# Two passes in place of three for the last 64 rows of a down projection

### Which function is being tuned?

```python
D_FF = 2752

def swiglu(x, w_gate, w_up, w_down):
    return (jax.nn.silu(x @ w_gate) * (x @ w_up)) @ w_down

def hybrid_layer(h, p_i, ...):
    h = h + 0.5 * swiglu(rmsnorm(h, ffn1_norm), ffn1_w_gate, ffn1_w_up, ffn1_w_down)
    ...   # recurrent and windowed attention branches, merged and added to h
    h = h + 0.5 * swiglu(rmsnorm(h, ffn2_norm), ffn2_w_gate, ffn2_w_up, ffn2_w_down)
    h = h + jax.nn.sigmoid(rmsnorm(h, ple_norm) @ ple_gate_w) * (p_i @ ple_proj_w)
    return h
```

### What was edited?

The last weight tile no longer holds rows 2624 to 2751. Both of its halves are loaded with the same 64 rows, 2688 to 2751. After the split the lower half (partitions 0 to 63) holds their low part and the upper half their high part, both in `wgt_hi`. The high part of the values stands on both halves; the low part on the upper half, with zeros below. High values times this tile give two of the three products in one pass, low values times it the third. The block comes by three loads in place of one, and is split by a cast and two subtracts. The turn of the last chunk has six transposes in place of four; the last pair puts features 128 to 191 on partitions 0 to 63 over what the pair before wrote there.

```diff
@@ -167,7 +167,7 @@
         silc = sb("silc", [P, 48])
         small = sb("small", [P, 352])
         lnc = W[:, 13136:13136 + 2 * DEPTH * 2 * KT]
-        yh_pad, yl_pad = xh[0:P // 2, 5, T:2 * T], xl[0:P // 2, 5, T:2 * T]
+        yl_pad = xl[0:P // 2, 5, T:2 * T]
 
         ident = cst[:, C_ID:C_ID + P]
         U = X[:, 2:4, :]
@@ -274,17 +274,17 @@
         def bank_of(key):
             return psum[:, unit(key)["bank"], :]
 
-        def ask_block(source):
-
-            s, block = len(split_blocks), fetch(source)
+        def ask_block(source, parts=()):
+
+            s, block = len(split_blocks), fetch(source, parts)
             block["release"] = (split_done, s + 1)
             split_blocks.append({"block": block, "release": None})
             asked.append(s)
 
-        def take_block(pe, source):
+        def take_block(pe, source, parts=()):
 
             if not asked:
-                ask_block(source)
+                ask_block(source, parts)
             s = asked.pop(0)
             block = split_blocks[s]["block"]
             assert block["shape"] == source.shape
@@ -292,12 +292,12 @@
             pe.wait_ge(split_done.sem, split_done.at(s + 1))
             return view(wgt_hi), view(wgt_lo), s
 
-        def fetch(source):
+        def fetch(source, parts=()):
 
             n, shape = len(blocks), source.shape
             slot = n % RING
-            raw_in[slot].sent += 16
-            blocks.append({"index": n, "source": source, "shape": shape, "size": int(np.prod(shape[1:])), "slot": slot,
+            raw_in[slot].sent += 16 * max(1, len(parts))
+            blocks.append({"index": n, "source": source, "parts": parts, "shape": shape, "size": int(np.prod(shape[1:])), "slot": slot,
                            "landed": raw_in[slot].sent, "release": None})
             return blocks[n]
 
@@ -417,13 +417,13 @@
 
             return t[:, kt * T:(kt + 1) * T] if kt < 16 else x[:, kt - 16, T:2 * T]
 
-        def ff_parts(t, x, m):
+        def ff_parts(t, x, m, half=P // 2):
 
             if m < 8:
                 return [(t[:, 2 * m * T:2 * (m + 1) * T], slice(0, P), slice(0, 2 * T))]
             if m < 10:
                 return [(x[:, 2 * m - 16:2 * m - 14, T:2 * T], slice(0, P), slice(0, 2 * T))]
-            return [(x[:, 4, T:2 * T], slice(0, P), slice(0, T)), (x[P // 2:, 5, T:2 * T], slice(P // 2, P), slice(T, 2 * T))]
+            return [(x[:, 4, T:2 * T], slice(0, P), slice(0, T)), (x[half:, 5, T:2 * T], slice(half, P), slice(T, 2 * T))]
 
         def qk_tile(g):
             return 4 * (0, 2, 1, 3)[g // 2] + 2 * (g % 2)
@@ -496,7 +496,7 @@
                 close_unit(key, ins)
 
             def tokens_by_features(name, kts, col0, ncols, tts, oh, ol, owner, mkblock, split_k=None, after=None, ready=None, mid=None,
-                                   each=None, chunks=None, order=None, late=None):
+                                   each=None, chunks=None, order=None, late=None, parts=None):
 
 
 
@@ -504,7 +504,9 @@
                 outs = {}
                 for b, (c, i) in enumerate(order or [(c, i) for c in range(ncols // BANK) for i in range(len(split_k))]):
                     k0, kn_ = split_k[i]
-                    wh, wl, n = take_block(pe, mkblock(k0, kn_, col0 + (chunks[c] if chunks else c) * BANK, BANK))
+                    stacked = parts and k0 + kn_ == kts
+                    wh, wl, n = take_block(pe, mkblock(k0, kn_, col0 + (chunks[c] if chunks else c) * BANK, BANK),
+                                           parts(c) if stacked else ())
                     for tt in tts:
                         if k0 == 0:
                             outs[c, tt] = open_unit(pe, (name, c, tt), owner)
@@ -514,8 +516,12 @@
                                 pe.wait_ge(out_of(ready(kt)), emptied(ready(kt)))
                             if late and kt == c == 0 and tt == tts[-1]:
                                 pe.wait_ge(out_of(late), emptied(late))
-                            ins = mm3(outs[c, tt], oh(kt, tt), ol(kt, tt), wh[:, k, :], wl[:, k, :],
-                                      kt == 0, kt == kts - 1)
+                            if stacked and kt == kts - 1:
+                                mm(outs[c, tt], oh(kt, tt), wh[:, k, :], False, False)
+                                ins = mm(outs[c, tt], ol(kt, tt), wh[:, k, :], False, True)
+                            else:
+                                ins = mm3(outs[c, tt], oh(kt, tt), ol(kt, tt), wh[:, k, :], wl[:, k, :],
+                                          kt == 0, kt == kts - 1)
                         if kt == kts - 1:
                             close_unit((name, c, tt), ins)
                         if mid and b == 0 and tt == tts[0]:
@@ -813,9 +819,16 @@
             def turn_hidden(n, c):
 
                 pe.wait_ge(out_of(("fu", n, c, 1)), emptied(("fu", n, c, 1)))
-                for m in range(2 if c < FF_CHUNKS - 1 else 1):
-                    cols = (2 * m * P, 2 * m * P + P) if c < FF_CHUNKS - 1 else (0, FF_LAST - P)
-                    transposes(("fT", n, 2 * c + m), "dve", [f_tok[c % 2][:, tt, lo:lo + P] for lo in cols for tt in range(TT)])
+                if c < FF_CHUNKS - 1:
+                    for m in range(2):
+                        transposes(("fT", n, 2 * c + m), "dve", [f_tok[c % 2][:, tt, lo:lo + P] for lo in (2 * m * P, 2 * m * P + P) for tt in range(TT)])
+                    return
+                key = ("fT", n, 2 * c)
+                o = open_unit(pe, key, "dve")
+                for at, lo, hi in ((0, 0, P), (T, FF_LAST - P, FF_LAST), (T, P, FF_LAST)):
+                    for tt in range(TT):
+                        ins = pe.transpose(o[0:hi - lo, at + tt * P:at + (tt + 1) * P], f_tok[c % 2][:, tt, lo:hi], ident)
+                close_unit(key, ins)
 
             def feed_forward(n, ready, mid=None, after=None):
 
@@ -862,9 +875,15 @@
                     if b == len(split_k) + 1:
                         after()
 
+                def last_rows(c):
+
+                    w = down[now["layer"] - 1][:, c * BANK:(c + 1) * BANK]
+                    k0 = (FF_TILES - 2) * P
+                    return ((slice(0, P), 0, w[k0:k0 + P]), (slice(0, P // 2), 1, w[D_FF - P // 2:D_FF]), (slice(P // 2, P), 1, w[D_FF - P // 2:D_FF]))
+
                 op = lambda t, x: lambda kt, tt: ff_at(t, x, kt)[:, tt * P:(tt + 1) * P]
                 tokens_by_features(("fd", n), FF_TILES, 0, D, range(2), op(yh, xh), op(yl, xl), "dve", rows, split_k, after=between,
-                                   ready=lambda kt: ("fT", n, min(kt // 2, 10)))
+                                   ready=lambda kt: ("fT", n, min(kt // 2, 10)), parts=last_rows)
 
             def next_layer(i, b):
 
@@ -1330,7 +1349,7 @@
 
                 act.wait_ge(psum_full.sem, filled(("fT", n, m)))
                 o = bank_of(("fT", n, m))
-                for dst, parts, cols in ff_parts(yh, xh, m):
+                for dst, parts, cols in ff_parts(yh, xh, m, 0):
                     x = o[parts, cols]
                     ins = act_(dst, x if len(dst.shape) == 2 else x.rearrange("p (j t) -> p j t", j=2))
                 ins.then_inc(act_part.sem, act_part.up())
@@ -1585,6 +1604,14 @@
                         sig, val = split_blocks[s - RING]["release"]
                         dve.wait_ge(sig.sem, sig.at(val))
                     r = raw[:, b["slot"], :size]
+                    if b["parts"]:
+                        one, two, half = slice(0, size // 2), slice(size // 2, size), slice(0, P // 2)
+                        v.tensor_copy(wgt_hi[:, s % RING, :size], r).then_inc(high_done.sem, high_done.up())
+                        dve.wait_ge(high_done.sem, high_done.now())
+                        v.tensor_tensor(wgt_lo[:, s % RING, one], r[:, one], wgt_hi[:, s % RING, one], ALU.subtract)
+                        v.tensor_tensor(wgt_hi[half, s % RING, two], r[half, two], wgt_hi[half, s % RING, two],
+                                        ALU.subtract).then_inc(split_done.sem, split_done.up())
+                        continue
                     v.tensor_copy(wgt_hi[:, s % RING, :size], r).then_inc(high_done.sem, high_done.up())
                     dve.wait_ge(high_done.sem, high_done.now())
                     v.tensor_tensor(wgt_lo[:, s % RING, :size], r, wgt_hi[:, s % RING, :size], ALU.subtract).then_inc(split_done.sem, split_done.up())
@@ -1968,7 +1995,6 @@
             v.memset(small[:, 322:323], 0.0).then_inc(tab_free.sem, tab_free.up())
             add_and_norm(range(2), lambda c, tt: ("ny", c, tt), ("gate", 1, 2, 0, 1), lambda: keep_up(("ny", 0, 1), 3))
             low_pairs("h1m", columns_of(1, 3))
-            v.memset(yh_pad.bitcast(F32), 0.0)
             v.memset(yl_pad.bitcast(F32), 0.0)
             v.memset(ones, 1.0)
             mlp(1, range(2))
@@ -2411,7 +2437,10 @@
                 dst = raw[:, b["slot"], :b["size"]]
                 if len(b["shape"]) == 3:
```

(5 more changed lines are left out.)

### Where does the old version spend its time?

One profiled execution on the slowest core, in us unless ns is written; L12 is line 12 of the kernel. 1 busy time (PEld: TensorE's weight loads), 2 busy tenths in 40 slices (PEclk: granted clock), 3 DMA queues, 4 the chain that ended last, 5 costly groups with the idle time before them and its releaser, 6 DMA issues.

```text
span 2698.6 us, 32512 instructions
## 1 busy us (share of the span) xinstructions
PE 2645.8 (98%) x13532; PEld 2144.1 (79%) x13532; DVE 1881.5 (70%) x2095; ACT 609.6 (23%) x1286; POOL 113.7 (4%) x90
## 2 busy tenths in 40 slices
PE   6999999999999999999999999999999999999999
PEld 3878778777777875899788888788888888878887
DVE  4566657755346558888876778787687677878766
ACT  2211111310211137212110332420021023342001
POOL 0000000000000012200000001010000000100000
PEclk8999999999999999999999999999999999999999
DMA  7432424344444543555555545355465554444653
GB/s 265 140 110 94 156 94 127 119 139 142 156 156 140 183 97 70 172 190 194 172 179 172 172 141 179 118 181 176 166 207 183 176 174 162 141 140 145 204 177 121
DMA packets 251618, 420.39 MB, mean 156 GB/s; under 512 B 35136, under 2 KB 92928, under 8 KB 251472
## 3 DMA queue, kind: packets, MB, share of 16 engines
q1 hardware_dynamic: 247968, 410.09, 46.3%
q0 software_dynamic: 2272, 5.07, 0.6%
q10 hardware_dynamic: 1232, 3.15, 0.3%
HBM read 417.22 MB, written 1.05 MB: 155 GB/s over the span
## 4 chain that ended last, share of the span: by engine, by line
PE 91%; DVE 4%; ACT 2%; issue 1%; DMA 1%; POOL 0%; ACTq 0%; DVEq 0%
PE psum L480 88%; PE psum L494 3%; DVE wgt_lo L1590 1%; DMA raw<-ada_w 1%; DVE wgt_hi L1588 1%; DVE psum L1920 0%; ACT n_prob_b L1090 0%; PE psum L753 0%; ACT xh L1090 0%; ACT L1090 0%; ACT W L1090 0%; DVE n_probT L1931 0%; DVE xl L1611 0%; DMA cst<-consts 0%; ACT psum L1090 0%
## 5 line engine op out<-in xcount | busy, mean ns | idle before, releaser
L1590 DVE TENSOR_TENSOR wgt_lo<-raw,wgt_hi 128x2048 fp32r<-128x2048 f32 (+2 forms) x344 | 771.7, 2243 | 11.8
L480 PE MATMUL psum<-wgt_hi,xh 128*128 128x512 f32 (+2 forms) x1840 | 707.7, 385 | 2.0 <-DVE xl L1599 1.4
L480 PE MATMUL psum<-wgt_hi,xl 128*128 128x512 f32 (+2 forms) x1840 | 699.9, 380 | 0.0
L480 PE MATMUL psum<-wgt_lo,xh 128*128 128x512 f32 (+2 forms) x1840 | 699.4, 380 | 0.0
L1588 DVE CAST wgt_hi<-raw 128x2048 fp32r<-128x2048 f32 (+2 forms) x344 | 411.7, 1197 | 278.1 <-PE psum L480 122.1
L480 PEld LDWEIGHTS psum<-wgt_hi,xh 128*128 128x128 f32 x1840 | 348.4, 189 | 76.6 <-issue 12.9
L480 PEld LDWEIGHTS psum<-wgt_hi,xl 128*128 128x128 f32 x1840 | 348.3, 189 | 66.9
L480 PEld LDWEIGHTS psum<-wgt_lo,xh 128*128 128x128 f32 x1840 | 348.6, 189 | 63.7
L480 PE MATMUL psum<-wgt_hi,yh 128*128 128x512 f32 x928 | 365.9, 394 | 1.5 <-DVE wgt_lo L1590 1.0
L480 PE MATMUL psum<-wgt_hi,yl 128*128 128x512 f32 x928 | 361.6, 390 | 0.0
L480 PE MATMUL psum<-wgt_lo,yh 128*128 128x512 f32 x928 | 361.4, 389 | 0.0
(11 more groups left out here) (217 smaller groups left out, 2074.9 us busy)
## 6 DMA issues: line engine op xcount, KB each, us to landing
raw<-mlp_w SPq DMA_DIRECT2D x64, 1024.0 KB, 5.3
raw<-w_in SPq DMA_DIRECT2D x60, 1024.0 KB, 5.0
raw<-ada_w SPq DMA_DIRECT2D x48, 1024.0 KB, 7.3
raw<-ffn_w_gate SPq DMA_DIRECT2D x40, 1024.0 KB, 5.1
raw<-ffn_w_up SPq DMA_DIRECT2D x40, 1024.0 KB, 5.1
raw<-ffn_w_down SPq DMA_DIRECT2D x40, 1024.0 KB, 5.0
raw<-ret_w_in SPq DMA_DIRECT2D x24, 1024.0 KB, 5.3
raw<-nat_w_in SPq DMA_DIRECT2D x12, 1024.0 KB, 6.2
```

The source lines that it names most:

```text
L480: return pe.matmul(o, l, r, start=start_, stop=stop, skip_group_check=True)
L1590: v.tensor_tensor(wgt_lo[:, s % RING, :size], r, wgt_hi[:, s % RING, :size], ALU.subtract).then_inc(split_done.sem, split_done.up())
```

### How long did it take before?

| | |
|---|---|
| median of 3 runs | 2701.78 us (2701.16 to 2702.18) |
| profiled execution | 2700.22 us, span 2698.6 us |
| TensorE busy | 2645.8 us, 98% of the span |
| VectorE busy | 1881.5 us, 70% |
| ScalarE busy | 609.6 us, 23% |
| mean granted TensorE clock | 0.993 of full speed |
| cast of a weight block (high part) on VectorE | mean 1197 ns, 344 times, three shapes |
| load queue (q1) | 410.09 MB, 46.3% of the DMA engines' time |
| HBM read | 417.22 MB, 155 GB/s |

### Did it help?

About level: a run takes 0.19% less time than it did.

| | before | after |
|---|---|---|
| median | 2702.03 us (14 runs, 2701.16 to 2704.09) | 2696.69 us (14 runs, 2694.39 to 2700.36) |
| profiled execution, its span | 2700.22 us, 2698.6 us | 2696.05 us, 2694.2 us |
| TensorE busy | 2645.8 us | 2640.6 us |
| VectorE busy | 1881.5 us | 1881.6 us |
| mean granted clock | 0.993 | 0.994 |

The ratio is 0.9981, with a 95% interval of 0.9974 to 0.9988.

The account below looks back on a forecast made before the run. TensorE, busy 98% of the span, was taken to bound the kernel: 3.6 us of products out and 0.7 us of transposes in make 2.9 us less, 2701.8 to 2698.9 us. The range was 2697.0 to 2701.5 us.

Parts of the forecast that it names:

- A product costs its step, not its recorded duration: Last weight tile, four down projections: 16 products fewer at 0.226 us each, not 0.39 us, so 3.6 us off TensorE.
- Eight transposes more: Turns of the last hidden features: six transposes for four, 8 more at 0.09 us, so 0.7 us come back.
- No new wait from three loads or the longer split: Last weight block: three loads replace one of 512 KB in 3.3 us, VectorE has room; no wait for loads expected.
- The split of the last block: VectorE, last half block: about 1.8 us of splitting, with two subtracts of 512 columns replacing one of 1.23 us.
- the ten products: TensorE's work left on the last half block: 10 products, 2.3 us, beside about 1.8 us of splitting.
- The way to a slower kernel, eight waits of 1 us: Loads or split land the last block late in eight places: about 2707 us; slower by more than 0.2%, chance 0.06.
- its range: Whole kernel: forecast time between 2697.0 and 2701.5 us; within 0.2% has a chance of 0.88.
- its sum: Whole kernel: products out less transposes in, 2.9 us less, from 2701.8 to 2698.9 us.

Follow-up runs that it names:

- second comparison: The changed kernel measured once more, unaltered, against the kernel before: 2696.93 us beside 2701.66 us, ratio 0.9983.

### Why was the prediction right in direction and short by 2.4 us?

**The main cause.** The kernel is faster because TensorE, busy 98% of the span, gives out 16 products fewer, one of three on the last weight tile of each down projection. In the trace of the changed kernel the four down projections are 0.69, 0.68, 0.76 and 0.71 us shorter, 2.84 us in all, and a second profile of it gives the same 2.84 us: 3.6 us of products gone, 0.76 us of transposes added. With the pass dropped from the kernel before, and nothing else changed, they shrank by 3.63 us; with a third pass put into the changed kernel they were 0.76 us longer than before, and the kernel took 2703.4 us beside 2701.7 us for the kernel before and 2696.9 us for the changed one.

**A product costs its step, not its recorded duration: right.** The forecast took 0.226 us for each, from start to start, and not the 0.39 us that the profile records for one. Leaving out 16 products shortened the trace by 3.63 us when they were spread over four projections, 3.63 us when all stood in the last one and 3.61 us when all stood in the first, which is 0.227 us each. The Trainium skill, in "TensorE: Matmul & The Clock Gate", section "Wait — 56ns, not 53.3ns?", has 215.7 ns from start to start for 512 columns at full clock. This trace has 227 ns for these fp32r products, each with stationary values of its own, so the measurement decides.

**Eight transposes more: right.** They were put at 0.09 us each, 0.7 us; two more in a turn took 0.21 us (0.57 us for six, 0.36 us for four), and the run with the third pass shows 0.76 us for all eight.

**No new wait from three loads or the longer split: right.** The small loads land in 2.7 and 3.0 us beside 3.3 us before, the subtracts take 0.14 us more than the one they replace, and TensorE's wait for the split weights in the first down projection is 0.3 us before and after. The split of the last block was put at about 1.8 us, and took 2.06 us by its rows (a cast of 0.69, subtracts of 0.69 and 0.68 us), still less than the 2.3 us of the ten products. The way to a slower kernel, eight waits of 1 us, didn't come about.

**Everything beside the products and transposes was put at nothing: this is the step that failed.** The forecast added up TensorE's products and transposes alone. It said nothing of the memset that the diff removes, nor of what TensorE's clock does from one execution to the next, and its range ended 1.9 us below its sum. The runs showed a stream that is 3.1 us shorter, not 2.9 us, and medians that moved by 5.3 us, 2.2 us beyond the stream.

**The memset** is the part of this that is shown. The removed memset of the high values' padding takes VectorE 0.27 us just ahead of the split of the first MLP's weights in layer two of the first block, for which TensorE waits 0.92 us in the kernel before; without the memset, in the kernel with the third pass, it waits 0.64 us. The stretch is 0.27 us shorter in every profile without the memset, and 0.02 us shorter with it put back. With it the stream's sum is 3.1 us, or 2698.9 us from 2702.0 us: still inside the range.

**The clock** is the candidate for the rest, and not shown to be its cause. The granted clock falls to half, 1.2 of 2.4 GHz, in short stretches of every profile: in six of the eight near 870 us, in the kernel before right after TensorE had waited 1.9 us for VectorE, and in all of them near 1541 and 2235 us, in runs of products of eight columns that start every 0.11 us. Between two profiles such a stretch is worth up to 1.7 us either way, whatever the kernel: at 870 us the clock over 10 us was 1.00 in one profile of the changed kernel and 0.83 in the other, and near 2235 us it was 0.77 and 0.89 over 15 us, which went with 1.6 us in time. Single executions of the changed kernel range over 6.0 us, twice the gain of the stream. The Trainium skill, in "TensorE: Matmul & The Clock Gate", section "Part 1: The HAM clock gate (the "warmup" mystery)", says that the number of products at the slow clock in a kernel's warm-up varies from run to run with the monitor's phase when the kernel starts. The eight profiles agree that the slow stretches vary between executions; no run here shows the phase.

**What stays open: the other 2 us.** In a second comparison the medians moved by 4.7 us, 1.6 us beyond the 3.1 us of the stream. With the memset put back into the changed kernel it was 4.6 us beside 2.9 us in the trace, and with one pass left out of the kernel before 5.0 us beside 3.6 us; these three, and the one with the third pass, share one set of 33 executions of the kernel before. The two kernels with all 16 products left out in one place have no such surplus (2.9 and 3.3 us beside 3.6 us), and the one with the third pass is 1.3 us slower than its trace explains (1.8 beside 0.5 us). The mean granted clock leans the same way in the first three: 0.9920 for the kernel before, 0.9926 for the changed one, 0.9925 with the memset back and 0.9932 with the pass left out. With the third pass it is 0.9919, and with the products left out in one place 0.9922 and 0.9916, beside 0.9921 for the kernel before in that comparison. Within the executions of the kernel before, 0.001 of clock goes with 0.7 us, so by estimate the clock would account for some 0.4 to 0.9 us of the surplus in the first three and for none of the third pass's. That is a correlation and not an experiment: why the clock should differ between these kernels is not shown, and the fall near 1110 us in the changed kernel cost nothing. Whether the rest is chance was not settled either: the second comparison's interval (2.4 to 7.0 us less) holds the stream's 3.1 us, the first one's (3.2 to 7.0 us less) just doesn't.

### What carries over to other kernels?

Where TensorE's stream has no gaps, a product taken out is worth its step from start to start, and what was put in to allow it (transposes, a memset less) counts at the same scale; a low and a high half that each fill 64 rows can share one pass. Look also at what else a diff removes: an instruction of 0.27 us in front of a wait is worth 0.27 us, far from the place that the change is about. For a gain of 0.1%, don't trust one profile's span: line up the same instructions of two profiles, see which differences repeat, and widen the range by what the clock does in the places where it falls.

### What did the runs show of the hardware that was not expected?

- A stretch at half clock is worth 1.6 us either way between executions of one kernel: -1.66 us near 2235 us in one profile of the changed kernel and -0.04 us in the other, each beside the same profile of the kernel before, at granted clocks of 0.89 and 0.77 over 15 us.
- A fall of the clock can cost nothing. In the changed kernel the granted clock was 0.50 from 1110.0 to 1113.4 us, and TensorE fell 1.49 us behind the kernel before; at 1130 us it was 0.27 us ahead, as in the kernel with the third pass, whose clock was full there, since VectorE's splits set the time of both.
- A subtract on 64 partitions took 0.68 us and one of the same 512 columns on 128 partitions 0.69 us, both more than half of the 1.23 us for 1024 columns.
- A load of 128 KB to 64 partitions took 3.0 us to land, longer than one of 256 KB to 128 partitions (2.7 us), which was queued just ahead of it.
